# Norms inside the projection, and one stage for turns, prompt attention and blocks, in a hybrid attention step on one core

## The diff under test

The norms leave the stage of their own and become `Norms`, which rides in the projection's slots 48 to 63: GpSimd's queue loads only the columns that are normed, once six slabs are stored, ScalarE squares and takes roots, VectorE sums and scales, GpSimd multiplies by the gains and stores the columns back into `proj`. The turns, prompt attention and the blocks' work become one stage: rows are loaded already normed, each tile is turned just before its first use, and the blocks' work (`Blocks`) is cut into steps of which each engine takes one per step of attention, from step 18 on. To make room in PSUM, attention has two banks for scores and two for outputs instead of three each. In decode each set of four pages is waited for by kind, the first kind's loads issued ahead of the second's.

```diff
+class Norms:
+    BEGIN = 51
+
...
+    def places(self, t):
+
+        (r0, rows), T = TILES[t], self.rows[t]
+        proj = self.d.proj[r0:r0 + rows, :]
+        pair = lambda v: v.rearrange("r (a n) -> r a n", a=2)
+        return [(proj[:, T_AQ:T_AV], T[0:rows, self.AQ:self.BQ]), (proj[:, T_BQ:T_KC], T[0:rows, self.BQ:self.KS]),
+                (pair(proj[:, T_KS:TW])[:, :, 0:HEAD], pair(T[0:rows, self.KS:self.W]))]
+
+    def load(self, pool, t):
+        pool.wait_ge(self.host.stored[t], (16 if t < PT else 64) * 6)
+        for there, here in self.places(t):
+            pool.dma_start(here, there).then_inc(self.tile_loaded[t], 16)
+
+    def store(self, pool, t):
+        pool.wait_ge(self.normed, t + 1)
+        for there, here in self.places(t):
+            pool.dma_start(there, here).then_inc(self.stored[t], 16)
...
+    def pool(self, pool):
+        pool.wait_ge(self.gains_ready, 2)
+        for t in range(2):
+            self.load(pool, t)
+        for t, (_, rows) in enumerate(TILES):
+            pool.wait_ge(self.scaled, t + 1)
+            for v, _, g in self.heads(t):
+                n, w = v.shape[1], v.shape[2]
+                last = pool.tensor_tensor(v, v, g.unsqueeze(1).broadcast_to([rows, n, w]), ALU.mult)
+            last.then_inc(self.normed, 1)
+            self.store(pool, t)
+            if t + 2 < 5:
+                self.load(pool, t + 2)
+        for t in range(5):
+            pool.wait_ge(self.stored[t], 48)
+
+    def act(self, act, g):
+        if g == self.BEGIN - 2:
+            act.wait_ge(self.dotted, 1)
+            act.activation(self.exps[:], self.dots[:], ACT.Exp).then_inc(self.exped, 1)
+        t, late = divmod(g - self.BEGIN, 2)
+        if not 0 <= t < 5:
+            return
+        rows = TILES[t][1]
+        if late:
+            act.wait_ge(self.summed, t + 1)
+            act.activation(self.rms[0:rows, t, 0:22], self.ss[0:rows, t, 0:22], ACT.Sqrt,
+                           bias=self.k.eps[0:rows, :]).then_inc(self.rooted, 1)
+            return
+        act.wait_ge(self.tile_loaded[t], 48)
+        if t:
+            act.wait_ge(self.summed, t)
+        at = 0
+        for v, _, _ in self.heads(t):
+            n, w = v.shape[1], v.shape[2]
+            last = act.activation(self.sq[0:rows, at:at + n * w].rearrange("p (h w) -> p h w", w=w), v, ACT.Square)
+            at += n * w
+        last.then_inc(self.squared, 1)
+
...
+            step(dve.tensor_scalar(k.neglam[:], k.neglam[:], -LAM0, None, ALU.add))
+        t, late = divmod(g - self.BEGIN - 2, 2)
+        if 0 <= t < 5 and late == 0:
+            rows = TILES[t][1]
+            dve.wait_ge(self.rooted, t + 1)
+            step(dve.reciprocal(self.rstd[0:rows, t, 0:22], self.rms[0:rows, t, 0:22]))
+            for v, c, _ in self.heads(t):
+                n, w = v.shape[1], v.shape[2]
+                last = dve.tensor_tensor(v, v, self.rstd[0:rows, t, c:c + n].unsqueeze(2).broadcast_to([rows, n, w]),
+                                         ALU.mult)
+            last.then_inc(self.scaled, 1)
+        t, late = divmod(g - self.BEGIN - 1, 2)
+        if 0 <= t < 5 and late == 0:
+            rows = TILES[t][1]
+            dve.wait_ge(self.squared, t + 1)
+            dve.tensor_reduce(ss[0:rows, t, 0:16], self.sq[0:rows, 0:1024].rearrange("p (h w) -> p h w", w=DC), AX_X, ALU.add)
+            step(dve.tensor_reduce(ss[0:rows, t, 16:22], self.sq[0:rows, 1024:1792].rearrange("p (h w) -> p h w", w=HEAD),
+                                   AX_X, ALU.add))
+            step(dve.tensor_scalar(ss[0:rows, t, 0:16], ss[0:rows, t, 0:16], 1.0 / DC, None, ALU.mult))
+            dve.tensor_scalar(ss[0:rows, t, 16:22], ss[0:rows, t, 16:22], 1.0 / HEAD, None, ALU.mult).then_inc(self.summed, 1)
+
...
+        norms = Norms(nc, d, k, a, x, sq, s)
...
+                norms.pool_begin(pool)
...
+                norms.pool(pool)
...
+                    norms.act(act, g)
...
+                step = Chain(dve, norms.dve_step)
                 for g in range(end):
                     a.dve_slot(dve, g)
+                    norms.dve(dve, g, step)
...
+class Blocks:
...
+    def pe(self, pe):
+        k, cx, cy = self.k, self.cx, self.cy
+        for p in range(PT):
+            for a in range(2):
+                last = pe.matmul(cx[32 * a:32 * a + 32, 0:HEAD], k.z[:, a, 30 - 2 * p:62 - 2 * p],
+                                 k.rows_p[:, p, T_KC + HEAD * a:T_KC + HEAD * a + HEAD], start=p == 0, stop=p == PT - 1)
+        last.then_inc(self.pooled, 1)
+        for _ in range(4):
+            yield
+        pe.wait_ge(self.normed, 1)
+        for b in range(DB + 1):
+            bank = cx if b < DB else cy
+            last = pe.transpose(bank[:, NBLK * (b % DB):NBLK * (b % DB) + NBLK], self.kc[:, b, :], k.ident[0:NBLK, 0:NBLK])
+        last.then_inc(self.turned, 1)
+        yield
+        yield
...
+        for t in range(PT):
+            pe.wait_ge(self.p_ready, 1)
+            if t == 0:
+                pe.wait_ge(self.d_out, 1)
+            else:
+                pe.wait_ge(self.p_copied, t)
+            for h in range(HB):
+                last = pe.transpose(cx[0:8, P * h:P * h + P], self.pc[:, HB * t + h, :], k.ident[:])
+            last.then_inc(self.p_turned, 1)
+            yield
+            pe.wait_ge(self.p_copied, t + 1)
+            if t == 0:
+                pe.wait_ge(self.bias_out, 4)
+            else:
+                pe.wait_ge(self.p_out, t)
+            for h in range(HB):
+                last = pe.matmul(cy[:, HEAD * h:HEAD * h + HEAD], self.pcT[:, t % 2, h, :], self.vc[0:8, DB, :],
+                                 start=True, stop=True)
+            last.then_inc(self.p_summed, 1)
+            yield
...
+    def dve(self, dve):
+        k, cx, cy, st = self.k, self.cx, self.cy, self.st
...
+        yield
+        dve.wait_ge(self.g_loaded, 16)
+        dve.wait_ge(self.drained, 4)
+        step(dve.tensor_tensor(self.sq[:], self.kc[:], self.kc[:], ALU.mult))
+        dve.tensor_reduce(self.ss[:, 0, :], self.sq[:], AX_X, ALU.add).then_inc(self.summed, 1)
+        yield
+        dve.wait_ge(self.rooted, 1)
+        step(dve.reciprocal(self.ss[:, 2, :], self.ss[:, 1, :]))
+        step(dve.tensor_tensor(self.kc[:], self.kc[:], self.ss[:, 2, :].unsqueeze(2).broadcast_to(
+            [NBLK, DB + 1, HEAD]), ALU.mult))
+        dve.tensor_tensor(self.kc[:], self.kc[:], self.g[:].unsqueeze(1).broadcast_to([NBLK, DB + 1, HEAD]),
+                          ALU.mult).then_inc(self.normed, 1)
...
+        for t in range(PT):
+            dve.wait_ge(self.p_turned, t + 1)
+            dve.tensor_copy(self.pcT[:, t % 2, :, :], cx[0:8, :].rearrange("p (h r) -> p h r", h=HB)).then_inc(self.p_copied, 1)
+            yield
+            dve.wait_ge(self.p_summed, t + 1)
+            if t >= 2:
+                dve.wait_ge(self.p_stored[t % 2], 16)
+            dve.tensor_copy(self.o[:, t % 2, :], cy[:]).then_inc(self.p_out, 1)
+            yield
 
...
+    TURN_AT = {0: (0,), 3: (1,), 8: (2,), 12: (3,), 15: (4,)}
+    TURNS = [t for i in sorted(TURN_AT) for t in TURN_AT[i]]
+    GUEST_FROM = 18
+    NQ = -(-XCH // 4)
     with Stage(nc, "pa") as s:
...
-        scores = [s.ps(f"scores{i}", [P, 512]) for i in range(3)]
+        scores = [s.ps(f"scores{i}", [P, 512]) for i in range(2)]
         tp = [s.ps(f"tp{i}", [P, 4, P]) for i in range(2)]
-        po = [s.ps(f"po{i}", [P, 4, HEAD]) for i in range(3)]
+        po = [s.ps(f"po{i}", [P, 4, HEAD]) for i in range(2)]
+        blocks = Blocks(nc, d, k, s)
...
+                for t in TURNS:
+                    r0, rows = TILES[t]
+                    for x, (c0, c1) in enumerate(((0, T_BQ), (T_BQ, TW))):
+                        sp.dma_start(tile(t)[0:rows, c0:c1], d.proj[r0:r0 + rows, c0:c1]).then_inc(rows_loaded[2 * t + x], 16)
...
                     t, sec = c // 3, c % 3
                     sp.wait_ge(finished, c + 1)
                     sp.dma_start(d.o_att[P * t:P * t + P, 512 * sec:512 * sec + 512],
                                  o[:, c % 2, :]).then_inc(stored[c % 2], 16)
+                    if c < DB:
+                        sp.dma_start(d.win_s[c, 0:WIN - DT, :], d.b_win[c, DT:WIN, :]).then_inc(kept, 16)
...
+                sp.wait_ge(kept, 16 * (3 * PT + 2 + 2 * DB))
...
+                def turn_rows(t):
+                    rows = TILES[t][1]
+                    for q in range(NQ):
+                        if q % 2 == 0:
+                            pe.wait_ge(rows_loaded[2 * t + q // 2], 16)
+                        n = NQ * TURNS.index(t) + q
+                        if n >= 2:
+                            pe.wait_ge(row_copied, n - 1)
+                        for c in range(4 * q, min(4 * q + 4, XCH)):
+                            last = pe.transpose(row_banks[n % 2][:, (c % 4) * P:(c % 4) * P + rows],
+                                                tile(t)[0:rows, X_COL[c]:X_COL[c] + P], k.ident[0:rows, 0:rows])
```

(56 more changed lines are left out.)

## What the kernel has to compute

```python
h = rms_norm(x, norm_g)
proj = jnp.einsum('btd,dn->btn', h, w_in)
qa = rms_norm(aq.reshape(B, T, H_A, 2, DQ_A), a_qk_g[0])
ka = rms_norm(ak.reshape(B, T, H_A, 2, DQ_A), a_qk_g[1])
oa = diff_attention(qa, kv_a[:, :, 0].reshape(B, L, H_A, 2, DQ_A), kv_a[:, :, 1], q_pos, jnp.arange(L), lam)
...
qb_ = rms_norm(bq.reshape(B, T, H_B, DH_B), b_qk_g[0])
new_b = jnp.stack([bkv[:, :, 0], bkv[:, :, 1], rms_norm(bkv[:, :, 2], b_qk_g[2]), bkv[:, :, 3]], axis=2)
new_w = jnp.stack([rms_norm(bkv[:, :, 4], b_qk_g[3]), bkv[:, :, 5]], axis=2)
...
o_cs = nsa_compressed_selected(qb_, kv_b, q_pos, b_cmp_w, b_qk_g[1])
...
hc, (C1, n1, m1) = mlstm_chunkwise(qc, kc, vc, gif[:, :, 0], gif[:, :, 1], C0, n0, m0)
mix = jnp.concatenate([ya, yb, yc], axis=-1)
y = x + jnp.einsum('btm,md->btd', mix, w_out.astype(f32)).astype(x.dtype)
```

## Where the time went without the edit

| what | us |
|---|---|
| median of 3 runs | 2011.16 (2010.23 to 2012.54) |
| the profiled execution, its own time | 2002.84 |
| its span in the trace | 2001.1 |
| TensorE (PE) busy | 1713.9 (86%) |
| VectorE (DVE) busy | 818.7 (41%) |
| ScalarE (ACT) busy | 590.5 (30%) |
| GpSimd (POOL) busy | 82.0 (4%) |

### Its profile

The page is one execution under the profiler, slowest core; times in us unless marked ns, Lnnn a source line. Parts: engine busy times, 40 slices in busy tenths (PEclk is TensorE's granted clock), DMA queues, the critical chain, the costliest instruction groups (busy, mean ns, idle before and its releaser), DMA issues. The chain is left out here.

```text
span 2001.1 us, 39059 instructions
## 1 busy us (share of the span) xinstructions
PE 1713.9 (86%) x14961; PEld 1320.6 (66%) x14961; DVE 818.7 (41%) x1592; ACT 590.5 (30%) x1353; POOL 82.0 (4%) x130
## 2 busy tenths in 40 slices
PE   6999998999998999999539965788888888449999
PEld 5888887877776777776437654666666566237776
DVE  4222211222655333344166742365555565465221
ACT  4212211221222212212143310454444454262110
POOL 3000000000000000000050010000000000020000
PEclk8999998999999999999858955999999999769999
DMA  6555655554223231352450005999999999173243
GB/s 200 159 182 180 190 173 173 182 174 141 99 90 103 72 99 53 86 128 82 157 208 27 27 12 183 372 358 375 364 351 350 369 367 374 37 266 128 95 128 108
DMA packets 213184, 361.28 MB, mean 181 GB/s; under 512 B 41229, under 2 KB 121566, under 8 KB 211142
## 3 DMA queue, kind: packets, MB, share of 16 engines
q1 hardware_dynamic: 212214, 356.16, 52.2%
q10 hardware_dynamic: 288, 2.10, 0.3%
q0 software_dynamic: 496, 0.53, 0.2%
HBM read 326.18 MB, written 36.79 MB: 181 GB/s over the span
## 5 line engine op out<-in xcount | busy, mean ns | idle before, releaser
L364 PE MATMUL pj_ps<-pj_whi,pj_xhi 128*128 128x512 f32 (+1 forms) x1024 | 415.9, 406 | 9.8 <-PEq L84 7.2
L365 PE MATMUL pj_ps<-pj_wlo,pj_xhi 128*128 128x512 f32 (+1 forms) x1024 | 401.1, 392 | 0.0
L366 PE MATMUL pj_ps<-pj_whi,pj_xlo 128*128 128x512 f32 (+1 forms) x1024 | 399.8, 390 | 0.0
L282 DVE TENSOR_TENSOR pj_wlo<-pj_w,pj_whi 128x1024 fp32r<-128x1024 f32 (+1 forms) x128 | 153.1, 1196 | 491.2 <-ACT pj_whi L242 489.9
L242 ACT ACTIVATE pj_whi<-pj_w 128x1024 fp32r<-128x1024 f32 (+1 forms) x128 | 132.5, 1035 | 561.7 <-DMA pj_w<-in_w_in 550.2
L364 PEld LDWEIGHTS pj_ps<-pj_whi,pj_xhi 128*128 128x128 f32 x1024 | 197.9, 193 | 69.3 <-issue 30.2
L366 PEld LDWEIGHTS pj_ps<-pj_whi,pj_xlo 128*128 128x128 f32 x1024 | 197.5, 193 | 40.4
L365 PEld LDWEIGHTS pj_ps<-pj_wlo,pj_xhi 128*128 128x128 f32 x1024 | 198.1, 193 | 34.0
L1347 PE MATMUL da_tp<-all_ident,da_pa 128*128 128x128 f32 x1024 | 148.6, 291 | 48.1 <-DMA da_pb<-in_cache_b_kv 46.4
L1467 ACT ACTIVATE da_kT<-da_tp 128x512 f32<-128x512 f32 x200 | 119.2, 596 | 224.0 <-PE da_tp L1347 224.0
L1347 PEld LDWEIGHTS da_tp<-all_ident,da_pa 128*128 128x128 f32 x1024 | 118.6, 148 | 69.2 <-DMA da_pb<-in_cache_b_kv 56.3
(11 more groups left out here) (513 smaller groups left out, 2199.0 us busy)
## 6 DMA issues: line engine op xcount, KB each, us to landing
da_pa<-in_cache_a_kv SPq DMA_DIRECT2D x256, 512.0 KB, 5.8
pj_w<-in_w_in SPq DMA_DIRECT2D x120, 512.0 KB, 4.8
px_pages<-in_cache_b_kv SPq DMA_DIRECT2D x256, 128.0 KB, 2.4
da_pb<-in_cache_b_kv SPq DMA_DIRECT2D x256, 128.0 KB, 6.2
ou_w<-in_w_out SPq DMA_DIRECT2D x32, 512.0 KB, 4.1
proj<-pj_out SPq DMA_DIRECT2D x52, 256.0 KB, 3.6
ap_rows_p<-proj SPq DMA_DIRECT2D x4, 1408.0 KB, 14.6
da_pw<-in_state_b_win SPq DMA_DIRECT2D x8, 512.0 KB, 7.8
```

The source lines that it names most:

```text
L282: dve.tensor_tensor(self.wlo[:, r, :, 0:n], self.w[:, r, :, 0:n], self.whi[:, r, :, 0:n], ALU.subtract).then_inc(self.wlo_ready, 1)
L364: pe.matmul(acc, hi, high, start=kc == 0, stop=False)
L365: pe.matmul(acc, hi, low, start=False, stop=False)
L366: last = pe.matmul(acc, lo, high, start=False, stop=kc == KC - 1)
```

## A guess before measuring

Serial waits, not TensorE's peak or DMA, were taken to bound both ends between projection and decode, TensorE the middle. There 67 + 111 + 70 = 248 us become 185, 63 less; 3 us charged to the projection: 1951 us, range 1932 to 1974.

## Timing with the edit

New time over old: 0.9691, so faster.

The kernel takes 1948.39 us (median of 4 runs, 1939.06 to 1951.81) against 2010.7 before: a ratio of 0.9691, 95% interval 0.9664 to 0.9719, or about 62 us. A profile is of a single execution, and that of before was on the quick side, so the profiled pair differs by less: spans of 1947.0 and 2001.1 us, 54 apart.

The account below looks back on a forecast made before the run.

Parts of the forecast that it names:

- the norms' chain held the stretch between the projection and attention: Between projection and attention: TensorE waits 38.9 us for GpSimd's gain products; moving the norms leaves first load and turns.
- the projection's own last stores: At the projection's end: its last stores and the barrier pass anyway, estimated at 12 us.
- 12 + 10 = 22 us: Projection's end to first turn: 12 us for last stores and barrier, 10 for the first tile's load.
- the blocks' 43.54 us of TensorE become 25 under attention at full clock: Blocks, moved under prompt attention: TensorE's 43.54 us at granted clock 0.52 become about 25 at full clock.
- 163: First turn to decode, in us: attention 111, turns 9, blocks 25, fewer banks and waits 12, tail and barrier 6.
- 111 + 9 = 120: Prompt attention with turns: attention stays 111 us, the turns' 14.92 us at 0.55 become about 9.
- 12 more for fewer score banks and waits: In merged attention: two score banks instead of three, in-order engine waits and slower clock climb cost 12 us.
- decode gains nothing from separate waits, as DMA is busy at 0.99: In decode: DMA stays at 0.99 for 473 us, so separate page waits gain nothing; it just starts earlier.
- the norms cost the projection 3 us: In the projection: the norms ride along for a charge of 3 us, with weights split two slots ahead.
- The mechanism that I feared: In the projection: late GpSimd transfers starve TensorE 5 us in each of 13 slots, 65 us, about 2015; slower 0.02.

## Afterwards

### Why the total was right and the terms were not

The predicted 1951 us stands against 1948.39, but by luck: errors of up to 20 us in both directions cancelled. The main cause of the 62 us is twofold, and the two halves are about equal. The first is the serial stage between the projection and prompt attention: norms moved into the projection, and the outputs' stores and the window's copies moved out of that stage, gave by themselves a ratio of 0.9883 (0.9841 to 0.9924), some 23 us (30 by the medians). The second is decode's waits for its two kinds of pages, two in place of one, with the loads of each kind together: by themselves 0.9888 (0.9851 to 0.9924), some 22 us (24 by the medians). The product is 0.9772. What remains to 0.9691, about 0.8% or 17 us (9 by the medians), is barely clear of the noise of the three ratios and was not run by itself; it is the merging of turns, attention and blocks into one stage. The traces put that at 8 us: from the projection's end to decode it took 207 us with norms and stores moved, and 199 with the stages merged as well.

- **That the norms' chain held the stretch between the projection and attention.** It did, but it hid a second limit. The forecast took out TensorE's wait of 38.9 us for the gain products; the stage also waited at its end for about 8 MB of copies and stores. With the norms alone moved, the kernel took 2008.72 us, a ratio of 0.9981, for TensorE then idled 21.6 us until these transfers had landed; with the transfers issued in the next stage as well, 1980.44. The forecast priced the projection's own last stores but never these, though its sum assumed that nothing else held the stage. The change moves them too. For the stretch from the projection's end to the first turn it had 12 + 10 = 22 us; it was 12.0.
- **That the blocks' 43.54 us of TensorE become 25 under attention at full clock.** This step failed. From the first score to decode the kernel took 182.3 us before and 183 after, where the forecast had 163. With the blocks started only behind attention it took 1941.52 us, not more than the change's 1948.39 (ratios 0.9651 and 0.9691, intervals overlapping): attention with the turns 118 us at a granted clock of 0.96 (the forecast had 111 + 9 = 120, and 12 more for fewer score banks and waits), blocks 64 at 0.53, 182 together. Mixed, they run at 0.79 on average. In the trace after, TensorE waits 4.24 us at 1061.9 for the blocks' norms, and then its matmuls run at the 1.2 GHz level until about 1106, though it is busy 20.00 of 20 us in 1080:1100; they do so again from about 1140 (granted 0.51 in 1140:1150), behind a wait of 1.51 us. Part of the idle time was hidden, 26 us becoming 17, and the clock took it back in busy time, 156 us becoming 166.
- **That the longest wait lowers the clock.** This was my reading after the result, and it is not shown. With the blocks' turn put two steps later that wait was gone, waits of 1.45, 0.87 and 0.39 us came in its place, the clock fell there too, and the time was 1944.65 us. The Trainium skill, "TensorE: Matmul & The Clock Gate", section "A second HAM failure mode: psum-queue depth-cycling", reports of another kernel, in bf16, that frequent short idles between groups of matmuls make the clock swing. That run is in line with it; but prompt attention alone, before, kept 1.00 through a wait of 1.42 us at 1078, so the cause is left open.
- **That decode gains nothing from separate waits, as DMA is busy at 0.99.** This step failed. The share was 0.99 before and after, yet decode took 488.3 us and then 469.0. DMA was not the only limit: a set of pages is loaded when a ring slot is free, and a slot is free when TensorE is through. Before, SyncE waited 77.8 us in decode for slots, and TensorE 45.6 for pages; with the waits apart 58.9 and 28.7. The share of 0.99 did not show that DMA could move no more: it moved 363 GB/s before and 370 with decode's part alone, at the same share. The order of the loads alone gave a ratio of 0.9972 (0.9944 to 1.0000), about a quarter of this half; the waits without the order were not run.
- **That the norms cost the projection 3 us.** This term was too small. The mechanism that I feared, slots in which TensorE starves, did not come: in the trace after it is busy 20.00 of 20 us in each stretch of 20 from 360 to 420, and 19.54 in the next. The cost was the stage's end behind slot 63, which waits for GpSimd's last tile: 8.86 us of idle time instead of 1.32, and a few matmuls at the lower clock behind it, 9 us in all. Of the idle time 4.3 us pass until GpSimd's last store has landed, and 3.17 in GpSimd's drain behind it. A further 6 us of the profiled pair come in slots 119 to 121, where the clock is lower for longer; with norms and stores moved alone that stretch was as short as before, so I don't count them. How much of the rest is the norms is less sure: the projection's last matmul starts at 970.0 to 979.2 us in the three traces without the norms in it, and at 983.9 to 997.7 in the five with them.

The terms, predicted and then as the profiled pair has them: from the projection's end to the first turn 22, against 16.0 to the first score, with the first tile's turns in it; from there to decode 163, then 183; projection 3, then 9 (16.5 with the longer stretch at the lower clock); decode 0, then -19.3. The error in the blocks was as large as the error in decode, with the other sign.

### What to carry to other kernels

Before a stage's compute chain is shortened, look for what else its end waits for: stores and copies that no one in the next stage reads can be issued there; here the moved norms gave a ratio of 0.9981 without that and 0.9883 with it. A stream that runs through a ring can be held by the loop of load, use and release even where DMA shows 0.99, as decode was, so wait for each part of a load where it is first used. Work put under another stage pays only if TensorE keeps its clock there: compare the granted clock of the mixed stretch with that of the two apart, here 0.79 against 0.96 and 0.53.

### What the runs showed of the hardware that I had not expected

- TensorE stayed at the lower clock for a long time while the profile has it busy without a break: 20.00 of 20 us at 0.50 in 1080:1100, in the trace after and in the run with the blocks' turn put two steps later alike.
- GpSimd's products took longer beside VectorE's instructions with two operands in SBUF. In the trace after, its pair of 128 x 512 products took 2.54 us at 391.31 and 2.55 at 418.48, with VectorE idle, but 3.60 at 379.67 and 3.54 at 408.06, with one subtraction of 128 x 1024 beside it. Of the last tile's two products of 32 x 512 the first took 3.35 us at 435.54, with two such subtractions from 435.39 to 437.7, and the second, behind them, 1.28. VectorE pays too: before the change its five products of a tile took 2.30 us at 1007.08 with GpSimd idle, and 3.57 at 1012.35 beside GpSimd's products. The Trainium skill, "GPSIMD Engine Reference", section "1. Specifications", says that GpSimd's way into SBUF is shared with VectorE, with contention when a VectorE instruction has two SBUF inputs. The traces agree, at 3.35 against 1.28 us and 3.57 against 2.30.
- GpSimd's drain at the end of the projection's first stage took 3.17 us, behind its last store, in each of the five traces in which it had carried the norms' stores; without them the stage changed within 1.32 to 1.35 us.
